# Stick-breaking attention woven into its five projections

## What was changed

Keys and queries alternate tile by tile, in the stream of weights too. One generator on each engine goes through all the tiles of sva, sk and sq in turn, svb and so; a second one, woven into it, holds the four groups. The scores of group 0 follow the second key tile, its sums the third key tile, its values the third query tile; the later groups follow two tiles apart, and each group's transposes become the input of one tile of so. Scores of groups 0 to 2 go to banks of Y, values to banks of W. The transposed outputs get memory of their own, so that the meetings of all three engines before and after the attention go. VectorE's splits wait until the first part of its side work for the tile is done (splits_last).

```diff
-    s += seq_tm("sva", 8, 512, 512) + seq_fm("sk", 8, D, 256) + seq_fm("sq", 8, D, 256)
+    s += seq_tm("sva", 8, 512, 512)
+    s += [q for pair in zip(seq_fm("sk", 8, D, 256), seq_fm("sq", 8, D, 256)) for q in pair]
...
+        RS = sb(c2.again(), "RR", [P, 2, D])
...
-        DH, DL = sbs(2, c, "YH", [P, 8, T], F32R)
-        RS = sb(c, "RR", [P, 2, D])
+        DH, DL = sbs(2, c2, "YH", [P, 8, T], F32R)
...
-        def pe_sb_scores(T_, g):
+        def pe_sb_scores(T_, g, banks):
+            T_.wait_ge("ev", ("sk", 2 * g))
+            T_.wait_ge("ev", ("sq", 2 * g))
             for h in range(NH):
                 hh = NH * g + h
                 r = rows_of(hh)
-                b = W.take(T_, ("sb", "z", g, h))
+                b = banks.take(T_, ("sb", "z", g, h))
...
+        def act_sb_softplus(A, g):
+            l = lp[g % 2]
...
-            y = Y.take(T_, ("sb", "y", g))
+            y = W.take(T_, ("sb", "y", g))
...
+        def so_part(g):
+            return lambda tt, f: sO[:, tt, (2 * g + f) * P:(2 * g + f + 1) * P]
+
+        def pe_sb_turn(T_, g):
+            pe_turn(T_, ("sot", g), so_part(g), 2, [("ev", ("sb", "y", g))])
+
+        def act_sb_turn(A, g):
+            act_turn(A, ("sot", g), 2, DH[:, 2 * g:2 * g + 2, :])
+
+        def dve_sb_turn(V, g):
+            dve_turn(V, ("sot", g), 2, DH[:, 2 * g:2 * g + 2, :], DL[:, 2 * g:2 * g + 2, :])
...
+        def tiles_sb(L):
+            if L.kind == "T":
+                yield from pe_tm_halves(L, "sva", 512, 5)
+                sk, sq = [pe_fm(L, name, XP, 8, D, 256, x_of(5)) for name in ("sk", "sq")]
+            else:
+                yield from ev_tm(L, "sva", 8, 512, 512, by_both(cols_of(sV)))
+                sk, sq = [ev_fm(L, name, D, 256, fm_both(dst)) for name, dst in (("sk", sK), ("sq", sQ))]
+            for _ in range(4):
+                next(sk)
+                yield
+                next(sq)
+                yield
+            if L.kind == "T":
+                yield from pe_tm(L, "svb", XP, 8, 512, 512, x_of(5))
+                yield from pe_tm(L, "so", (DH, DL), 8, D, D, lambda kx: [turned(("sot", kx // 2), 2)], True)
+            else:
+                yield from ev_tm(L, "svb", 8, 512, 512, by_both(cols_of(sV[:, :, 512:D])))
+                yield from ev_tm(L, "so", 8, D, D, final=residual(A2, RS, 6), ahead=True)
...
         def pe_sb(T_):
-            def early():
-                for point in (("ev", ("sk", 4)), ("ev", ("sk", 6)), ("ev", ("sq", 4)), ("ev", ("sq", 6)), ("cs",)):
-                    T_.wait_ge(*point)
-                pe_sb_scores(T_, 0)
-                yield
-                pe_sb_scores(T_, 1)
-                yield
-
-            weave(pe_tm(T_, "svb", XP, 8, 512, 512, x_of(5)), early())
-            for g in range(4):
-                pe_sb_sums(T_, g)
-                if g + 2 < 4:
-                    pe_sb_scores(T_, g + 2)
-                for tt in range(2):
-                    T_.wait_ge("ev", ("svb", 0, tt, 0))
-                pe_sb_values(T_, g)
+            yield
+            yield
+            yield
+            yield
+            pe_sb_scores(T_, 0, Y)
+            yield
+            yield
+            pe_sb_sums(T_, 0)
+            pe_sb_scores(T_, 1, Y)
+            yield
+            pe_sb_values(T_, 0)
+            yield
+            pe_sb_sums(T_, 1)
+            pe_sb_scores(T_, 2, Y)
+            yield
+            pe_sb_values(T_, 1)
+            pe_sb_turn(T_, 0)
+            yield
+            pe_sb_sums(T_, 2)
+            pe_sb_scores(T_, 3, W)
+            yield
+            pe_sb_turn(T_, 1)
+            for tt in range(2):
+                T_.wait_ge("ev", ("svb", 0, tt, 0))
+            pe_sb_values(T_, 2)
+            pe_sb_sums(T_, 3)
+            yield
+            pe_sb_turn(T_, 2)
+            pe_sb_values(T_, 3)
+            yield
+            pe_sb_turn(T_, 3)
+            yield
 
...
+            act_sb_scores(A, 0)
+            act_sb_softplus(A, 0)
+            yield
+            yield
+            act_sb_scores(A, 1)
+            act_sb_sums(A, 0)
+            act_sb_softplus(A, 1)
+            yield
+            act_sb_values(A, 0)
+            yield
+            act_sb_scores(A, 2)
+            act_sb_sums(A, 1)
+            act_sb_softplus(A, 2)
+            yield
+            act_sb_values(A, 1)
...
+            for g in range(3):
+                yield
                 dve_sb_sums(V, g)
-                if g + 1 < 4:
-                    dve_sb_softplus(V, g + 1)
-                if g + 2 < 4:
-                    dve_sb_scores(V, g + 2)
+                dve_sb_scores(V, g + 1)
+                yield
+                dve_sb_softplus(V, g + 1)
+                yield
+                if g:
+                    dve_sb_turn(V, g - 1)
+                if g == 2:
+                    dve_sb_sums(V, 3)
+                yield
+            for g in (2, 3):
+                yield
+                dve_sb_turn(V, g)
+                yield
 
 
...
-            run(pe_tm_halves(T_, "sva", 512, 5))
-            run(pe_fm(T_, "sk", XP, 8, D, 256, x_of(5)))
-            run(pe_fm(T_, "sq", XP, 8, D, 256, x_of(5)))
-            pe_sb(T_)
-            meet(T_, "sb")
-            pe_turn(T_, "sot", part(sO), 8, [])
-            run(pe_tm(T_, "so", (DH, DL), 8, D, D, [turned("sot", 8)], True))
+            weave(tiles_sb(T_), pe_sb(T_))
...
+            V.splits_last = True
+            tiles, side = tiles_sb(V), dve_sb(V)
+            weave(islice(tiles, 14), side, lambda: refill(V, None, True), lambda: next(side, None))
+            V.splits_last = False
+            run(tiles)
```

More of the change, by code:

```diff
@@ L2 @@
 from contextlib import ExitStack
+from itertools import islice
 import numpy as np
@@ L1976, in act_sb_scores @@
         def act_sb_scores(A, g):
-            z, l = zz[g % 3], lp[g % 2]
+            z = zz[g % 3]
             if g >= 3:
@@ new lines, in act_sb @@
+        def act_sb(A):
+            yield
[17 more added lines that the diff above has]
+            act_sb_values(A, 1)
+            act_sb_turn(A, 0)
+            yield
+            act_sb_scores(A, 3)
+            act_sb_sums(A, 2)
+            act_sb_softplus(A, 3)
+            yield
+            act_sb_turn(A, 1)
+            act_sb_values(A, 2)
+            act_sb_sums(A, 3)
+            yield
+            act_sb_turn(A, 2)
+            act_sb_values(A, 3)
+            yield
+            act_sb_turn(A, 3)
+            yield
@@ L2058, in early, with dve_sb @@
+        def dve_sb(V):
+            for _ in range(4):
                 yield
-                pe_sb_scores(T_, 1)
                 yield
-            weave(pe_tm(T_, "svb", XP, 8, 512, 512, x_of(5)), early())
-            for g in range(4):
-                pe_sb_sums(T_, g)
-                if g + 2 < 4:
-                    pe_sb_scores(T_, g + 2)
-                for tt in range(2):
-                    T_.wait_ge("ev", ("svb", 0, tt, 0))
-                pe_sb_values(T_, g)
-        def act_sb(A):
-            def early():
-                act_sb_scores(A, 0)
+            yield
+            V.wait_ge("cs")
+            dve_sb_scores(V, 0)
+            yield
+            dve_sb_softplus(V, 0)
+            yield
+            yield
+            for g in range(3):
@@ L2074, in early @@
                 yield
-                act_sb_scores(A, 1)
+                dve_sb_sums(V, g)
+                dve_sb_scores(V, g + 1)
                 yield
-            weave(ev_tm(A, "svb", 8, 512, 512, by_both(cols_of(sV[:, :, 512:D]))), early())
-            for g in range(4):
-                act_sb_sums(A, g)
-                if g + 2 < 4:
[L2082 to L2087, removed]
+                dve_sb_softplus(V, g + 1)
@@ L2088, in early @@
                 yield
-                dve_sb_softplus(V, 0)
-                dve_sb_scores(V, 1)
+                if g:
+                    dve_sb_turn(V, g - 1)
+                if g == 2:
+                    dve_sb_sums(V, 3)
                 yield
[L2093 to L2096, removed]
-                if g + 1 < 4:
-                    dve_sb_softplus(V, g + 1)
-                if g + 2 < 4:
-                    dve_sb_scores(V, g + 2)
+            for g in (2, 3):
+                yield
+                dve_sb_turn(V, g)
+                yield
@@ L3352, in scalar @@
             refill(A, t)
[L3353 to L3359, removed]
+            weave(tiles_sb(A), act_sb(A))
             meet(A, "so")
```

## What the kernel has to compute

```python
z = jnp.einsum('bhtd,bhsd->bhts', qb, kb).astype(jnp.float32) * scale
causal = jnp.arange(end)[None, :] < jnp.arange(start, end)[:, None]
log_keep = jnp.where(causal, jax.nn.log_sigmoid(-z), 0.0)
between = lax.cumsum(log_keep, axis=3, reverse=True) - log_keep
w = jnp.where(causal, jnp.exp(jax.nn.log_sigmoid(z) + between), 0.0)
outs.append(jnp.einsum('bhts,bhsd->bhtd', w.astype(vb.dtype), vb))
...
return o @ w_out
```

## Baseline

| what | value |
|---|---|
| median of three runs | 2790.64 us (2788.99 to 2792.49) |
| the profiled execution | 2788.26 us |
| its span | 2786.1 us |
| TensorE busy over the span | 2639.0 us, 95% |
| VectorE busy | 1946.9 us, 70% |
| ScalarE busy | 1528.6 us, 55% |
| share of TensorE in the chain that ended last | 85% |
| mean granted clock of TensorE | 0.972 |

### One profiled run, no edit

How to read it: one execution, slowest core, us unless ns; L and a number is a source line. 1 busy time by engine, 2 the same in 40 slices (tenths; PEclk the granted TensorE clock), 3 DMA queues, 4 the chain that set the end, 5 groups by cost and what they waited for, 6 DMA issues and landing times.

```text
span 2786.1 us, 34409 instructions
## 1 busy us (share of the span) xinstructions
PE 2639.0 (95%) x14799; PEld 2281.5 (82%) x14799; DVE 1946.9 (70%) x1940; ACT 1528.6 (55%) x1602; POOL 50.7 (2%) x38
## 2 busy tenths in 40 slices
PE   8999989998999998999878999999999999979998
PEld 7999877796998877998766888888888888867886
DVE  4457689565556665445547898988989898976854
ACT  4436445443444353434536777777777777755742
POOL 0000000000001000001000000000000000010000
PEclk9999999998999999999878999999999999989999
DMA  6545333452555534585227999999999999965332
GB/s 249 191 173 185 133 121 122 166 196 92 185 192 202 181 136 168 183 225 191 93 84 277 346 358 347 359 341 341 359 346 358 345 357 348 359 243 191 137 121 77
DMA packets 88640, 632.28 MB, mean 227 GB/s; under 512 B 9792, under 2 KB 9808, under 8 KB 13472
## 3 DMA queue, kind: packets, MB, share of 16 engines
q1 hardware_dynamic: 84496, 610.24, 59.7%
q0 software_dynamic: 3984, 19.76, 2.6%
HBM read 625.77 MB, written 4.19 MB: 226 GB/s over the span
## 4 chain that ended last, share of the span: by engine, by line
PE 85%; DVE 10%; ACT 3%; DMA 1%; issue 1%; DVEq 0%; POOL 0%; SPq 0%; ACTq 0%; POOLq 0%
PE pw L714 14%; PE pw L715 14%; PE pw L716 14%; PE py L714 12%; PE py L715 11%; PE py L716 11%; DVE lo L696 3%; ACT hi L693 1%; DMA raw<-in_wts 1%; PE pw L2404 1%; DVE XL L908 1%; PE pw L2341 1%; PE pw L870 1%; PE pw L2342 1%; PE pw L895 1%
## 5 line engine op out<-in xcount | busy, mean ns | idle before, releaser
L696 DVE TENSOR_TENSOR lo<-raw,hi 128x2048 fp32r<-128x2048 f32 x406 | 926.1, 2282 | 406.0 <-ACT hi L693 405.7
L693 ACT ACTIVATE hi<-raw 128x2048 fp32r<-128x2048 f32 x414 | 786.0, 1900 | 411.2 <-PE py L716 327.0
L714 PE MATMUL pw<-XH,hi 128*128 128x256 f32 x1688 | 484.0, 287 | 14.6 <-DVE lo L696 5.1
L715 PE MATMUL pw<-XL,hi 128*128 128x256 f32 x1688 | 481.9, 285 | 0.0
L716 PE MATMUL pw<-XH,lo 128*128 128x256 f32 x1688 | 481.7, 285 | 0.0
L696 DVE TENSOR_TENSOR lo<-raw,hix 128x2048 fp32r<-128x2048 f32 x168 | 385.0, 2292 | 53.5 <-ACT hix L693 49.6
L715 PE MATMUL pw<-lo,GH 128*128 128x512 f32 x896 | 354.2, 395 | 0.0
L714 PEld LDWEIGHTS pw<-XH,hi 128*128 128x128 f32 x1688 | 328.4, 195 | 19.9 <-DVE lo L696 6.1
L693 ACT ACTIVATE hix<-raw 128x2048 fp32r<-128x2048 f32 x168 | 321.7, 1916 | 39.2 <-PE py L716 37.6
L715 PEld LDWEIGHTS pw<-XL,hi 128*128 128x128 f32 x1688 | 328.4, 195 | 1.1
L716 PEld LDWEIGHTS pw<-XH,lo 128*128 128x128 f32 x1688 | 328.3, 194 | 0.0
(11 more groups left out here) (509 smaller groups left out, 3840.0 us busy)
## 6 DMA issues: line engine op xcount, KB each, us to landing
raw<-in_wts SPq DMA_DIRECT2D x577, 1024.0 KB, 4.8
GB<-in_rows POOLq DMA_DIRECT2D x8, 1024.0 KB, 4.9
scratch_bias<-dr POOLq DMA_DIRECT2D x1, 3072.0 KB, 36.0
BI<-scratch_bias POOLq DMA_DIRECT2D x1, 2048.0 KB, 12.0
raw<-in_wts SPq DMA_DIRECT2D x3, 512.0 KB, 3.2
raw<-in_wts SPq DMA_DIRECT2D x2, 576.0 KB, 3.6
X<-in_x SPq DMA_DIRECT2D x1, 1024.0 KB, 5.4
nrow<-in_rows POOLq DMA_DIRECT2D x2, 512.0 KB, 4.6
```

What stands on the lines that cost most here:

```text
L693: L.e.activation(hi, raw, ACT.Copy).then_inc(*L.up("hi", n))
L696: L.e.tensor_tensor(lo, raw, f32(hi), ALU.subtract).then_inc(*L.up("lo", n))
L714: T_.e.matmul(o, x[0], w[0], start=first, stop=False)
L715: T_.e.matmul(o, x[0], w[1], start=False, stop=False)
```

## Measured

The edit saved 1.1% of the run time.

| | median | runs |
|---|---|---|
| before | 2791.05 us | 4, from 2788.99 to 2792.49 |
| changed | 2757.11 us | 4, from 2755.44 to 2762.04 |
| ratio | 0.9885 | 95% interval 0.987 to 0.9901 |

The kernel became 33.9 us faster; by the interval of the ratio the gain is between 27.6 and 36.3 us (2791.05 times 0.0099 and 0.013). The profiled execution of the changed kernel took 2762.04 us, the slowest of its four, with a span of 2759.9 us; the one of before took 2788.26 us.

What follows compares the result with a forecast made beforehand. The prediction took TensorE to bound the kernel: up to 22 us of waits and up to 12 us from the clock make 34 us at most, less 5 us for waits that stay, 29 us: 2761 us, range 2753 to 2773.

Steps and rivals of the forecast that it cites:

- 22 us of waits: Attention stretch, TensorE: up to 22 us of waits go, 10.7 us for the weights' exponential and 9.4 us for the first softplus among them.
- 5 us off the whole sum: Whole gain: 5 us taken off the 34 us at most, for waits that stay.
- three sources: Waits that stay, 5 us together: last group's weights beside first output tiles, values' evacuation before use, a late split.
- softplus chain of about 10 us: Each group, ScalarE and VectorE: about 10 us of chain against two tiles, 12 us, between scores and sums.
- splits two tiles ahead: Weight tiles: split two tiles ahead, so a VectorE late by some us shouldn't stop TensorE.
- 12 us at most from the clock: Attention stretch: with the clock at 1.00, 53.05 us of TensorE work shrinks by up to 0.23 of itself, 12 us.
- the banks in one sentence: Score banks: taken from the value banks, so they don't hold up the projections; no size given.
- The strongest way to the other side: ScalarE and VectorE fall behind, TensorE waits about 9 us in each of four groups: 2797 us; slower had chance 0.03.
- 29 us: Whole kernel: the gain that reaches the end, as nothing after the output projection changes; 2761 us.

## Review

### Why the prediction was right

**The cause.** The change makes the kernel faster because TensorE has projection tiles to work on while ScalarE and VectorE compute a group's softplus and weights. In the stage (the five projections and the attention between them, 143.68 us before and 113.21 us after) TensorE's idle time falls from 22.30 to 3.00 us, and its busy time falls from 121.38 to 110.21 us for the same 807 matmuls; the stage is 30.47 us shorter. That the place among the tiles carries it is shown by a kernel that keeps keys and queries in turn, the outputs' own memory and the missing meetings, and puts the attention back behind its projections, with its banks and the time of VectorE's splits as before: it took 2787.26 us beside 2788.8 us for the kernel before, again with 10.7 us of waits for the exponential and 9.4 us for the softplus. The later splits (splits_last) were not tried by themselves, so what they add is not shown.

**The waits.** The prediction counted 22 us of waits that could go, and took 5 us off the whole sum for waits that stay. 19.30 us went, and 3.00 us of idle time are left in the stage. The 5 us came from no row, so there is some luck in how close the total came. Of their three sources only one shows, the copy of values before their use, with 0.4 us. The largest wait left, 1.2 us, is one that the prediction took for solved: the scores of the last group stay in the ring of banks that the sums use (W), and wait until VectorE's subtraction has emptied one.

The reasoning was that a group's softplus chain of about 10 us fits under two tiles of about 6 us between its scores and its sums, and that splits two tiles ahead leave some slack. In group 1 the chain, from the minimum to the masked softplus, took 9.2 us (1338.98 to 1348.17 us). TensorE now waits 0.6 us in all for the softplus of the groups, instead of 9.4 us for the first alone, and for no split. For the last group the reasoning was wrong: only one tile stands between its scores and its sums. That tile took 7.1 us (1377.88 to 1385.00 us), transposes and values of earlier groups filled most of the rest, and TensorE waited 0.2 us. So the chain fits, with little to spare.

**The clock.** The prediction took 12 us at most from the clock, as 0.23 of 53.05 us of busy time at a mean of 0.77. The stage's busy time fell by 11.17 us. The prediction's unspoken premise was that the clock had fallen because TensorE waited, and not because of the small fp32 matmuls of the attention. With extra matmuls in the waits of the kernel before and all else as it was, the granted clock of the attention stretch was 1.00 instead of 0.77, and the kernel took 2780.8 us, 8.0 us less than before. This is what the clock gives without any overlap, and with the extra matmuls paid for; the rest needs the overlap. The Trainium skill, in "TensorE: Matmul & The Clock Gate" (What's actually happening), says that the gate follows how busy the array has recently been; this run agrees. The length of a wait alone does not tell whether the clock falls: in the changed kernel a wait of 1.2 us before the last group's scores was followed by 3.5 us at a mean of 0.53, while with the scores in the ring of the sums waits of 1.7 and 1.2 us before other groups' scores left it at 1.00. Why is open.

**What else carries it.** The prediction named the banks in one sentence and the turn of keys and queries not at all. The turn is needed for the sum to come true. With all keys ahead of all queries the stage is 18.1 us longer than that of the changed kernel (131.28 against 113.21 us, 2777.59 us in all): the first group can't start until its queries are there, two tiles later, the last two groups are pressed together, and what is pushed past the last tiles has nothing beside it. In that kernel the scores of one more group come from the ring of the sums, but they waited 1.2 us for it, no longer than the last group's do in the changed kernel. The banks matter less: with the scores of all groups in the ring that the sums use, the stage is 6.2 us longer (119.43 us, 2764.39 us in all). These are not shares that add up: with the attention back behind its projections, the new order of tiles and all else that was kept were worth 2.5 us of the stage together.

**The rival.** The strongest way to the other side was that ScalarE and VectorE, with splits and softplus in one order, fall behind and TensorE waits some 9 us per group, for 2797 us, a figure that was not worked out from rows. The two were busy for 68.00 and 68.99 us of 113.21 us, and all the waits that the trace names for TensorE in the stage come to 3.0 us. It came a little nearer in the kernel with keys first, where late transposes cost TensorE 4.7 us at once.

**What is left over.** Forecast were 29 us, the stage gave 30.5, the medians differ by 33.9. The last 3.4 us are not in the stage, and nothing shows them to come from the change: in six profiles the stage began between 1293.02 and 1299.63 us, with the same work ahead of it, and the profiled run of the changed kernel was the slowest of its four. That run and the profiled one of before differ by 26.2 us only (2762.04 and 2788.26 us), so in this pair the rest of the program took 4 us longer, while by the medians it took 3.4 us less. The gain's interval, 27.6 to 36.3 us, holds the stage's 30.5 us.

### What to carry to other kernels

When a chain through several engines leaves TensorE idle, count its waits twice: once as idle time, and again as what the busy time beside them grows by at a lower clock (a mean of 0.77 here). Here it was 19.3 and 11.2 us. To cover the chain, first arrange that its inputs come early (here the first group starts after three tiles of keys and queries in turn, and after five with all keys first), then check that the woven work doesn't take the buffers that the dense work turns on. The Trainium skill says in "Perfetto Trace Analysis" (Optimization Strategy) that regimes with different busiest engines may gain by interleaving. In this case TensorE was the busiest engine in both stretches (50.00 of 50.00 us in the projections, 53.05 of 75.30 us in the attention, with VectorE and ScalarE busy for 41.33 and 43.58 us there), and the second was held up by waits; interleaving the two took 30.5 us off a stage of 143.7 us all the same.

### What the runs showed of the hardware

That useless work can pay was not expected so plainly: 182 matmuls that nobody reads made the kernel 8.0 us faster, since they held the granted clock at 1.00. In one line of the values' matmuls all 32 took 275 ns there; in the kernel before, with the waits empty, the same 32 took 275 to 423 ns, 356 ns in the median. That matters as a measurement, too: a matmul's duration taken from a stretch with waits says little about what it will cost elsewhere.

A change of ScalarE's table from exponential to logarithm cost the load and no more: in the changed kernel the exponential ended at 1342.26 us, the load began at 1342.28 us and took 1.28 us, and the logarithm started at 1343.57 us.
